# Late steps of each scan head moved beside the next head's levels, and the latents' out-gate activated on whole tiles

## The diff under test

The late steps become four pieces (`tail`): 0 is `dS` and the states, 1 is `oA` and its square, 2 the mean and the root, 3 the scaling. For heads 1 to 3 they stand beside levels 1 to 4 of the next head, ahead of that level's beat; for heads 0 and 4 they stay behind the head. Beats 7 and 8 of a head then follow `kT` at once. Heads 2 and 4 get second homes for `HQ` and `HS` in `AB`, where head 1's queries and forget gates lay, and the last forget products of a head go to `tots`, two sets in `CO`. GpSimd and VectorE start a head behind `kT` of the one before. The latents' out-gate is copied raw, one Silu for each whole tile stands behind the last `qkT` copy, and the four latent `out_gate` multiplications move into levels 0 to 3 of head 1.

```diff
+BEATS, TAIL = LEVELS + 2, 4
+def beside_level(tail, u, l):
+    if u > 1 and 0 < l <= TAIL:
+        tail(u - 1, l - 1)
...
-        HQ = [view(HG, 0, 512), view(HG, 512, 512)]
+        HQS = [[view(HG, 0, 512), view(HG, 512, 512)], [view(AB, 2048, 512), view(AB, 4096, 512)]]
+        HSS = [view(HG, 2816, 512), view(AB, 0, 512)]
+        def set_of(u):
+            return int(u > 0 and u % 2 == 0)
...
-            yield mul(HT[d][l % 2][:, 0:n], T2[:, :, 0], T2[:, :, 1])
+            yield mul(tots[:, set_of(u), d, :] if l == LEVELS - 1 else HT[d][l % 2][:, 0:n], T2[:, :, 0], T2[:, :, 1])
...
@@ TensorE
+                    piece(l)
                     beat(u, l)
...
                 finish(("kT", u), last)
-                beat(u, LEVELS)
-                pe.wait_ge(kT_ready, u + 1)
-                ps = start(("dS", u))
+                for i in range(LEVELS, BEATS):
+                    beat(u, i)
+            def tail(v, i):
+                if i == 0:
+                    pe.wait_ge(kT_ready, v + 1)
+                    ps = start(("dS", v))
...
+                if i == 1:
+                    pe.wait_ge(hs_ready, v + 1)
+                    pe.wait_ge(st_ready, v + 1)
+                    ps = start(("oA", v))
...
@@ ScalarE
-                fn = ACT.Silu if wc == W_AG else ACT.Copy
+                fn = ACT.Silu if wc == W_AG and tiles[0] == 0 else ACT.Copy
...
+            def tail(v, i):
+                if i == 1:
+                    ps = group(("oA", v))
+                    step(A(HSQ, ps, ACT.Square), osq_ready)
+                if i == 2:
+                    act.wait_ge(ossq_ready, v + 1)
+                    step(A(hst[:, 4:8], hst[:, 0:4], ACT.Sqrt), orms_ready)
...
+                if tiles[0]:
+                    for t in tiles:
+                        step(A(OA(t), OA(t), ACT.Silu), ag_ready)
...
@@ GpSimd
-                    wait_full(pool, ("oA", u - 1))
+                    wait_full(pool, ("kT", u - 1))
+                if u > 2:
+                    wait_full(pool, ("oA", u - 2))
...
@@ VectorE
-                    wait_full(dve, ("ss", 0, 2 * PH - 1) if u == 1 else ("oA", u - 1))
+                    wait_full(dve, ("ss", 0, 2 * PH - 1) if u == 1 else ("kT", u - 1))
...
+                    if l == LEVELS - 1:
+                        dve.sem_inc(hs_ready, 1)
+                    piece(l)
                     beat(u, l)
+                    if u == 1 and l < NT - 1:
+                        out_gate(l + 1)
...
-            for t in range(1, NT):
-                beside.before(("win", W_AG, 1, t))
-                out_gate(t)
+            beside.before(("qkT", 1))
...
@@ every engine
-                scan(u, lambda u, i: attention_beat(beat_of(u, i), HB, NT * HB))
+                levels(u, lambda u, i: attention_beat(beat_of(u, i), HB, NT * HB), lambda l: beside_level(tail, u, l))
+            for i in range(TAIL):
+                tail(NT - 1, i)
```

More of the change, by code:

```diff
@@ L119, in plan_groups, with levels @@
     names = []
-    def scan_and_attention(u, beat):
+    def tail(v, i):
+        if i in (0, 1):
+            names.append(("dS" if i == 0 else "oA", v))
+    def levels(u, beat, piece):
         names.append(("diag", u))
@@ L166, in plan_groups @@
     names.extend(("win", w, a, 0) for w, a in WIN)
-    scan_and_attention(0, lambda u, i: None)
+    levels(0, lambda u, i: None, lambda l: None)
+    for i in range(TAIL):
+        tail(0, i)
     names.append(("qkT", 0))
@@ L662, in _, with levels @@
             bl = [slice(b * P, (b + 1) * P) for b in range(4)]
-            def scan(u, beat):
+            def levels(u, beat, piece):
+                hq = HQS[set_of(u)]
                 for d in range(2):
@@ L697, in scan @@
[L697 to L706, removed]
@@ L860, in edge @@
                     last.then_inc(signal, 1)
-            scan(0, lambda u, i: None)
+            levels(0, lambda u, i: None, lambda l: None)
+            for i in range(TAIL):
+                tail(0, i)
             turn_qk([0])
@@ L1569, in scan, with tail @@
+                for i in range(LEVELS, BEATS):
+                    beat(u, i)
+            def tail(v, i):
+                if i == 0:
+                    dve.wait_ge(hg_ready[1], (LEVELS + 1) * (v + 1))
+                    ps = group(("dS", v))
+                    if v == 0:
+                        step(V.tensor_copy(NST[0], ps[:, 0:512]))
+                        step(V.tensor_copy(NST[1], ps[:, 512:1024]), *freed(("dS", v)), nst_ready, st_ready)
+                        return
                     for d in range(2):
-                        tot = HT[d][(LEVELS - 1) % 2]
@@ L1591, in scan @@
-                for x in freed(("oA", u)) + [oa_ready]:
-                    dve.sem_inc(x, 1)
-                beat(u, LEVELS + 1)
+                if i == 2:
+                    beside.before(("oA", v))
+                    dve.wait_ge(osq_ready, v + 1)
+                    step(V.tensor_reduce(hst[:, 8:12], HSQ.rearrange("p (b n) -> p b n", b=4), AX, ALU.add))
+                    step(V.tensor_scalar(hst[:, 0:4], hst[:, 8:12], 1.0 / P, EPS, ALU.mult, ALU.add), ossq_ready)
+                if i == 3:
+                    ps = psum(("oA", v))
+                    dve.wait_ge(orms_ready, v + 1)
+                    step(V.reciprocal(hst[:, 12:16], hst[:, 4:8]))
+                    for b in range(4):
+                        t, h = unit_block(v, b)
+                        o = OA(t)[:, h * P:(h + 1) * P]
+                        step(V.scalar_tensor_tensor(o, ps[:, b * P:(b + 1) * P], hst[:, 12 + b:13 + b], o,
+                                                    ALU.mult, ALU.mult))
+                    for x in freed(("oA", v)) + [oa_ready]:
+                        dve.sem_inc(x, 1)
```

100 lines of the change are left out of this document (46 added, 54 removed).

## The program it belongs to

```python
def hgrn2_mixer(aq, ai, af_f, af_b, ag, lb_f, lb_b, g_norm, s0_f, s0_b):
    q = silu(split_heads(aq)); i = split_heads(ai)
    k_f, lf_f = gates(af_f, lb_f)            # k = 1 - f, log f
    k_b, lf_b = gates(af_b, lb_b)
    o_f, s_f = hgrn2_chunk_scan(q, k_f, i, lf_f, s0_f)
    o_b, s_b = hgrn2_chunk_scan(flip(q), flip(k_b), flip(i), flip(lf_b), s0_b)
    o = o_f + flip(o_b)
    o = o * rsqrt(mean(o * o) + EPS) * g_norm
    return o * silu(ag), s_f, s_b
```

## Where the time went without the edit

| | |
|---|---|
| median of the runs | 2570.18 us |
| the profiled execution: time, span | 2568.39 us, 2566.6 us |
| busy: TensorE, VectorE, ScalarE, GpSimd | 78%, 68%, 37%, 38% of the span |
| granted TensorE clock, mean | 0.928 |
| DMA | 805.61 MB, 314 GB/s on average |
| the four latent heads | about 550 to 888 us |

### One profiled run, no edit

How to read it: one execution, slowest core, us unless ns; L and a number is a source line. 1 busy time by engine, 2 the same in 40 slices (tenths; PEclk the granted TensorE clock), 3 DMA queues, 4 the chain that set the end, 5 groups by cost and what they waited for, 6 DMA issues and landing times. The chain is left out here.

```text
span 2566.6 us, 27319 instructions
## 1 busy us (share of the span) xinstructions
PE 1998.7 (78%) x6925; PEld 1099.8 (43%) x6925; DVE 1739.5 (68%) x3937; ACT 958.4 (37%) x2464; POOL 965.5 (38%) x806
## 2 busy tenths in 40 slices
PE   6978897955666797768698876777768788687876
PEld 2667844845555543357455322222223222232322
DVE  2732277776766678767787777676677777677774
ACT  1402144254333333412333444443434444344443
POOL 0020022541221222302233564554545666466654
PEclk9998999978888899989899998999999999999999
DMA  8845678851111288869798999999999999999997
GB/s 321 286 144 168 219 300 312 318 191 66 66 66 59 100 337 340 330 231 390 281 374 318 421 421 394 420 405 391 421 381 412 422 422 421 421 394 422 421 422 326
DMA packets 113309, 805.61 MB, mean 314 GB/s; under 512 B 12596, under 2 KB 14006, under 8 KB 17046
## 3 DMA queue, kind: packets, MB, share of 16 engines
q0 software_dynamic: 93760, 680.96, 66.3%
q1 hardware_dynamic: 17704, 118.17, 12.6%
q10 hardware_dynamic: 1712, 4.98, 0.5%
HBM read 800.79 MB, written 3.28 MB: 313 GB/s over the span
## 5 line engine op out<-in xcount | busy, mean ns | idle before, releaser
L1156 POOL DMA_INDIRECT RG<-in_uv,idxs x264 | 348.8, 1321 | 529.1 <-DVE pl L1407 275.9
L914 ACT ACTIVATE agel<-apre 128x1 f32<-128x1 f32 x640 | 129.1, 202 | 967.0 <-DVE apre L1379 963.5
L570 PE MATMUL pl<-RG,BP 128*128 128x512 f32 x576 | 294.0, 637 | 111.8 <-ACT BP L930 110.9
L570 PE MATMUL pl<-RING,BP 128*128 128x512 f32 x576 | 284.1, 626 | 68.8 <-ACT BP L930 66.6
L595 PE MATMUL pa<-HL,RING 128*128 128x512 f32 (+2 forms) x960 | 315.9, 488 | 10.1 <-DVEq L427 8.6
L1379 DVE CUSTOM_DVE_ANT_0 R<-RG,AB 128x1024 f32<-128x1024 f32 x201 | 246.3, 1229 | 104.4 <-DMA RG<-in_uv,idxs 84.0
L1156 POOL DMA_INDIRECT RING<-in_uv,idxs x168 | 248.2, 1478 | 171.9 <-PE pl L570 86.5
L1379 DVE CUSTOM_DVE_ANT_0 R<-RING,AB 128x1024 f32<-128x1024 f32 x168 | 205.8, 1225 | 102.8 <-DMA RING<-in_uv,idxs 76.3
L595 PEld LDWEIGHTS pa<-HL,RING 128*128 128x128 f32 x960 | 166.9, 197 | 151.5 <-issue 119.3
L570 PEld LDWEIGHTS pl<-RG,BP 128*128 128x128 f32 x576 | 99.9, 192 | 298.6 <-ACT BP L930 223.6
L930 ACT ACTIVATE BP<-CT,wexp 128x128 f32<-128x128 f32 x480 | 192.7, 402 | 58.5 <-PE pl L570 20.4
(11 more groups left out here) (262 smaller groups left out, 3156.5 us busy)
## 6 DMA issues: line engine op xcount, KB each, us to landing
RING<-in_in_slabs SPq DMA_DIRECT2D x42, 1024.0 KB
RING<-in_pq_slabs SPq DMA_DIRECT2D x24, 1152.0 KB
RING<-in_ada_slabs SPq DMA_DIRECT2D x16, 1024.0 KB
RING<-in_out_slabs SPq DMA_DIRECT2D x12, 1024.0 KB
RG<-in_col_slabs POOLq DMA_DIRECT2D x8, 1024.0 KB, 7.0
RING<-in_o_slabs SPq DMA_DIRECT2D x8, 1024.0 KB
RG<-in_uv,idxs POOLq DMA_INDIRECT x297
RING<-in_uv,idxs POOLq DMA_INDIRECT x168
```

The source lines that it names most:

```text
L570: last = nc.tensor.matmul(acc[:, c * 512:(c + 1) * 512], DG[:, k % 2, :], bufs[k % len(bufs)][:, D + c * 512:D + (c + 1) * 512], start=Fal ...
L914: A(agel[:, par, k:k + 1], apre[:, par, k:k + 1], ACT.Gelu).then_inc(gel_done, 1)
L1156: nc.gpsimd.indirect_dma_start(out=bufs[b], out_offset=None, in_=uv, in_offset=bass.IndirectOffsetOnAxis(ap=idxs[:, par, k:k + 1], axis=0) ...
```

## Timing with the edit

New time over old: 0.9928, so faster.

The changed kernel takes 2556.42 us (median of 12 runs, 2545.61 to 2562.52), the kernel before beside it 2570.55 us (12 runs): a ratio of 0.9928, with a 95% interval of 0.9910 to 0.9946. Unedited, it ran once more with the last experiments: 2556.84 against 2572.58 us, 0.9949 (0.9931 to 0.9967). So the change wins 14.1 and 15.7 us by the medians, 18.5 and 13.1 us by the ratios. 2550 us were predicted, with a range of 2539 to 2563. The prediction set its line between faster and same at 0.5%: the interval of the first measurement lies beyond that line, the interval of the second holds it.

A forecast was written before the change was run, and what follows sets the result against it. The prediction took the four latent heads as bound by a chain of VectorE's waits. Its terms, 16 between heads, 2 inside levels and 0 ahead, summed to 18 us off 2568.4: 2550 us, range 2539 to 2563.

The forecast's parts named there:

- The bound and the way through: Four latent heads: bound by a chain of VectorE's waits; the later gathers' stretch moves earlier but does not shorten.
- Between the heads, 16 us: At the three junctions, moving late steps away wins VectorE idle time: 6.7, 2.6 and 6.6 us, together 16 us.
- Inside the levels, +2: Levels of heads: late pieces and moved slots cost -2.4, -0.4, -1.6 and win 4 and 2.5, sum +2 us.
- Head 4's own late steps: Behind head 4: they have nothing beside them and stay as they are.
- Ahead of the heads, 0: Out-gates: 1.2 us won ahead of the heads, 1.2 lost in head 1; removed table loads stood in waits; together 0.
- Thin cover: Rival, 0.16: clock stays 1.2 GHz where heads meet, slow diagonals, levels win nothing; 3 us won, 2565 us.
- Tables: Rival, 0.05: ScalarE's table loads set the pace ahead of the heads; 15 fewer win 19 us more, 2531 us.
- TensorE as the chain of the levels: Rival, 0.07: clock falls through heads 2 to 4, ordinary levels wait 2.5 instead of 0.73 us; slower, 2585 us.
- nothing arrives: Rival, 0.06: heads wait for something that does not move, a gather or longer turned-keys wait; 2568 us.

The follow-up runs named there:

- six products: The changed kernel with six products of the identity with itself, results overwritten, on TensorE ahead of the diagonals of heads 2 to 4: 2548.95 us, ratio 0.9910.
- front only: The kernel before with only the out-gate edits (raw copies, whole-tile Silus, multiplications in head 1's levels): 2577.25 us, ratio 1.0013.
- late steps only: The changed kernel with the out-gate edits undone; late steps, second homes and new slot places stay: 2557.05 us, ratio 0.9942.
- two slots: The changed kernel with slots 55 to 69 moved into VectorE's waits, two at each junction between heads: 2551.01 us, ratio 0.9925.
- one slot: The changed kernel with one slot per junction, in the wait for turned keys; others behind takes or in head 4's late steps: 2548.24 us, ratio 0.9907.
- none between takes: The changed kernel with seven slots moved behind both takes, slot 69 to head 4's late steps: 2548.63 us, 0.9884; with identity products ahead of diagonals 2548.07, 0.9883.
- One slot plus six products: The changed kernel with one slot at each wait for turned keys and six identity products ahead of the diagonals of heads 2 to 4: 2549.91 us, ratio 0.9916.
- late steps plus six products: The changed kernel with the out-gate edits undone and six identity products ahead of the diagonals of heads 2 to 4: 2550.68 us, ratio 0.9920.

## Afterwards

### Why the prediction was right, and where its sizes were off

- **The bound and the way through** held. The heads are a chain of VectorE's waits, and in all 14 profiles the time behind them is 1675 to 1682 us.
- **Between the heads, 16 us**: measured 13. From head 1 to 2, 3.05 + 0.98 + 2.20 = 6.2 us stay (5.9 predicted) and 6.4 are won; 2 to 3, 8.4 - 2.68 - 2.87 = 2.9 (2.6 predicted); 3 to 4, 12.0 - 3.46 - 1.11 - 3.65 = 3.8 (6.6 predicted). The step that was mis-sized is "TensorE idles about 1.5 us there, not 8, so I take 2.05 and 2.2 us of wait". It idled 1.90 us into head 2, and the clock stayed up; into head 4 it idled 2.49 us, and the clock fell. The six products showed that the diagonal's wait there is the clock's. Into head 3 the wait lay inside the bounds given. The wait for the turned keys, taken as unchanged, also grew by 1.1 us into head 4.
- **Inside the levels, +2**: the sum held, in part by luck. From 11.6 us, take the junctions' 13.1 and give back the out-gates' 2.0 and head 4's own tail, 1.65 (its waits for the square and for `po` were 3.98 and 3.61, now 5.33 and 3.91): 2.2. Of the parts, `oA` in head 2 costs 2.50 us of wait as worked out, and the 2.50 behind slots 62 and 63 is down to 0.74. Slot 61's 2.25 and the 1.26 for `dS` in head 4's level 1 were taken as 1.5 and 0.4, and for the 1.32 and 2.03 us of wait behind `dS` (652.53 and 814.94), where an ordinary level has 0.73, nothing was set. That the total came within 0.2 us is these errors and the small waits that went making each other up.
- **Head 4's own late steps**, said to "stay as they are", took 1.65 us more.
- **Ahead of the heads, 0**: held, in two pairs of runs (front only, late steps only), to about 0.2 to 0.3%, which is 5 to 8 us. The out-gates in head 1 cost 2.0 to 2.6 us and not 1.2, within the bounds given. The Trainium skill (ScalarE: Activation LUTs, What ACT_TABLE_LOAD costs) would have made an estimated 40 us of the loads; that the gelus' wait grew by what the loads had taken, and that the time stayed, shows that they cost nothing where ScalarE waits anyway.
- **The rivals.** *Thin cover* was half true: slow diagonals into heads 3 and 4, but not into head 2, and the levels won. *Tables*, *TensorE as the chain of the levels* (clock 0.83 as before) and *nothing arrives* fell.
- **The time**: 18 us were forecast, and the sign that was named for it, heads that end about 18 us earlier against their start, came in at 11.6. The junction into head 4 (2.8: the diagonal 1.45, the keys 1.1, beat 8 0.3), head 4's tail (1.65) and the out-gates (0.8) are 5.3 us of the difference; the median ended 6 us above 2550.
- **Slips in the working.** 2.9 + 1.3 - 1.7 is 2.5 and not 2.4, and in *thin cover* the diagonal into head 3 would have cost 0.8 more than was taken (2.6 - 1.8), not 1.3. Neither moves a forecast by over half a microsecond.

What stays open: every version that won more (two slots, one slot, six products, none between takes) ended at heads of 305 to 308 us, and two such edits together won no more than one. Where slots moved, the rows show new waits that take the place of old ones (behind the second slot, for the value product into head 4, for beat 8); that this is the whole reason was not shown. Two versions ran beside the change. One slot plus six products is 6.9 us below it, all its runs (2545.46 to 2552.39) below all of the change's (2555.38 to 2563.90); late steps plus six products is 6.2 us below, and two of its runs, 2555.86 and 2555.88, lie above the change's lowest. The others ran at other times, when the kernel before took 2569.89 to 2575.31 us, so their medians do not compare with the change's; their ratios do. Only none between takes, with and without the six products, has an interval (0.9859 to 0.9908) wholly below both of the change's (0.9910 to 0.9946 and 0.9931 to 0.9967). The six products alone are the shortest edit, but their 0.9886 to 0.9934 overlaps with both.

### What to carry to other kernels

Where a stretch is a chain of waits, price a move by the idle time of the engine that the chain runs through, junction by junction; that gave the gain here to a few us. Then look at what TensorE does just ahead of each product that the chain waits for: whatever fills VectorE there can leave TensorE idle, and the clock hands the time back one step later. A few products without use in a wait that is surely idle hold the clock up, but only as long as nothing makes TensorE late for them.

### What the runs showed of the hardware

- 2.49 us of idle TensorE ahead of the diagonal went with the 1.2 GHz level (5.47 us for 16 products), 1.90 us did not (3.84). Behind 3.29 us the same 8 products took 2.72 us in one profile and 3.67 in the other of the same kernel, so idle time is no sure sign. With six products, 1.60 us of work, and 0.93 us of idle time behind them, the clock was 1.00.
- The change profiled twice had heads of 313.3 and 312.0 us, with 2.87 and 3.81 us of wait for the same diagonal. Three kernels with the late steps between the heads had 324.9, 332.0 and 331.9; how much of that is their edits and how much chance is not shown, as none of them was profiled twice. A term of 2 or 3 us can't be read from one pair of spans; it can be read from its own row.
- A table load does not wait for what its activation waits for. In the change, ScalarE's timeline has

```profile
788.54 1.28 ACT L945 ACT_TABLE_LOAD   x1 [0.24 <-ACT RING L1084]
799.12 0.20 ACT L945 ACTIVATE agel<-apre 128x1 f32<-128x1 f32 x1 [9.29 <-DVE apre L1426]
```

  the load at once behind the engine's last work, and the gelu 9.29 us behind the load. So idle time hides it; at a busy junction it does not hide (617.87 and 619.71 above).
